# A new order for the transposes of probabilities, the value products and the SiLUs of z in an eight-core decoder kernel

### What does this kernel compute?

```python
h = rmsnorm(x, pre_norm_g[0])
proj = h @ w_in                      # q, k, v for 3 groups x 16 heads x 64, and z
q, k = rope(q), rope(k)
for g, (window, dilation) in enumerate(((128, 1), (512, 4), (2048, 16))):
    o_g, lse_g = dilated_window_attention(q[g], k[g], v[g], dilation, window // dilation)
wts = softmax(lse over g)
o = sum(wts[g] * o_g)
y = (o * silu(z)) @ w_out
x = x + rmsnorm(y, post_norm_g[0])
x = x + (p[0] @ ple_w_proj[0]) * sigmoid(x @ ple_w_gate[0])
```

### Which lines change?

On TensorE the second transpose goes behind projection 4, the first value product behind projection 5, the other transposes behind projections 6 and 7, and the second value product behind projection 8. VectorE takes the first near copy behind chunk 6 instead of ahead of chunk 5. On ScalarE the high part of the pass's fifth weight block moves ahead of the third copy of probabilities. At the end of the last pair the order beside the z projections changes likewise, three SiLUs go between the copies of probabilities, `norm_z(5)` goes ahead of the near copy, and the first product of `mix` does not wait for the last near copy any more (it doesn't write bank_o). No instruction is added or dropped but waits.

```diff
@@ mix @@
                     if n < 2:
                         pe.wait_ge(s_zn, HPAIRS)
-                        pe.wait_ge(s_o, 2 * HPAIRS)
+                        if n == 1:
+                            pe.wait_ge(s_o, 2 * HPAIRS)
@@ tensor, pass of the loop @@
                         transpose(hp - 1, 0)
+                        project(hp, 4)
                         transpose(hp - 1, 1)
-                        project(hp, 4)
+                        project(hp, 5)
                         times_v(hp - 1, 0)
-                        project(hp, 5)
+                        project(hp, 6)
                         transpose(hp - 1, 2)
-                        project(hp, 6)
+                        project(hp, 7)
                         transpose(hp - 1, 3)
-                        project(hp, 7)
-                        times_v(hp - 1, 1)
...
                     project(hp, CV)
+                    if hp > 0:
+                        times_v(hp - 1, 1)
                     project(hp, CV + 1)
@@ tensor, after the loop @@
                 transpose(last, 0)
+                project_z(4)
                 transpose(last, 1)
-                project_z(4)
+                project_z(5)
                 times_v(last, 0)
-                project_z(5)
                 transpose(last, 2)
+                transpose(last, 3)
                 project_z(6)
-                transpose(last, 3)
                 project_z(7)
                 times_v(last, 1)
@@ scalar @@
                     if before:
+                        if not now:
+                            z_silu(0)
+                            z_silu(1)
                         prob_copy(hp - 1, 1)
-                        prob_copy(hp - 1, 2)
                     if now:
                         w.act_hi(act, n + 4)
                     if before:
+                        if not now:
+                            z_silu(2)
+                        prob_copy(hp - 1, 2)
                         prob_copy(hp - 1, 3)
...
-                for hp in range(HPAIRS):
+                for hp in range(3, HPAIRS):
                     z_silu(hp)
@@ vector @@
-                    if hp > 0:
-                        near_copy(hp - 1, 0)
                     for c in range(5, NKQ):
                         turn(hp, c)
                         if c not in KEY_CHUNKS:
                             rotate_queries(hp, c)
+                        if hp > 0 and c == 6:
+                            near_copy(hp - 1, 0)
...
                 norm_z(4)
+                norm_z(5)
                 near_copy(last, 0)
-                for hp in range(5, HPAIRS):
+                for hp in range(6, HPAIRS):
                     norm_z(hp)
                 near_copy(last, 1)
```

### Where does the old version spend its time?

One profiled execution on the slowest core, in us unless ns is written; L12 is line 12 of the kernel. 1 busy time (PEld: TensorE's weight loads), 2 busy tenths in 40 slices (PEclk: granted clock), 3 DMA queues, 4 the chain that ended last, 5 costly groups with the idle time before them and its releaser, 6 DMA issues. The chain is left out here.

```text
span 654.9 us, 12221 instructions; the slowest of 8 cores (643.5 to 654.9 us)
## 1 busy us (share of the span) xinstructions
PE 608.7 (93%) x4652; PEld 569.4 (87%) x4652; DVE 389.9 (60%) x928; ACT 272.2 (42%) x683; POOL 242.9 (37%) x245
## 2 busy tenths in 40 slices
PE   3999999999999998998998998997999998998998
PEld 2589888988988998988988988996789988998988
DVE  4666296396486486577477477460654154998332
ACT  5743125316306306216315325244652323887431
POOL 4358145355364354354444544200000010896010
PEclk9999799999999999999999999997999999999878
DMA  8926023322322412412403403342467964877551
GB/s 245 329 83 194 0 65 103 92 65 82 113 64 69 126 56 73 131 35 94 130 10 120 129 2 112 115 132 94 161 224 216 307 209 126 259 232 218 169 153 32
DMA packets 24777, 84.63 MB, mean 129 GB/s; under 512 B 3056, under 2 KB 4752, under 8 KB 24592
## 3 DMA queue, kind: packets, MB, share of 16 engines
q1 hardware_dynamic: 24384, 83.73, 42.1%
q10 hardware_dynamic: 336, 0.13, 0.1%
HBM read 83.33 MB, written 0.52 MB: 128 GB/s over the span
## 5 line engine op out<-in xcount | busy, mean ns | idle before, releaser
L145 PE MATMUL all_bank_p<-layer_h_hi,all_w_hi 128*128 128x336 f32 (+2 forms) x480 | 166.5, 347 | 11.4 <-DVE layer_h_lo L1037 11.4
L146 PE MATMUL all_bank_p<-layer_h_lo,all_w_hi 128*128 128x336 f32 (+2 forms) x480 | 161.0, 335 | 0.0
L147 PE MATMUL all_bank_p<-layer_h_hi,all_w_lo 128*128 128x336 f32 (+2 forms) x480 | 160.7, 335 | 0.0
L193 POOL TENSOR_TENSOR all_w_lo<-all_w_raw,all_w_hi 128x1024 fp32r<-128x1024 f32 x39 | 92.8, 2379 | 143.8 <-ACT all_w_hi L187 143.8
L145 PEld LDWEIGHTS all_bank_p<-layer_h_hi,all_w_hi 128*128 128x128 f32 x480 | 91.5, 191 | 19.5 <-issue 13.5
L147 PEld LDWEIGHTS all_bank_p<-layer_h_hi,all_w_lo 128*128 128x128 f32 x480 | 91.4, 191 | 6.2
L146 PEld LDWEIGHTS all_bank_p<-layer_h_lo,all_w_hi 128*128 128x128 f32 x480 | 91.6, 191 | 5.2
L765 ACT ACTIVATE at_x_or_values_and_prob<-at_x_or_values_and_prob,at_bias 80x712 f32<-80x712 f32 x32 | 28.5, 892 | 144.2 <-DVE at_bias L995 144.2
L944 DVE TENSOR_TENSOR at_rope_parts_or_mixed<-all_bank_p,all_sin 64x160 f32<-64x160 f32 (+3 forms) x120 | 69.5, 579 | 1.6
L493 PE MATMUL all_bank_p<-all_h_queries,all_w_raw 128*128 128x160 f32 x368 | 54.9, 302 | 0.0
L941 DVE TENSOR_TENSOR at_rope_parts_or_mixed<-all_bank_p,all_cos 128x512 f32<-128x512 f32 (+2 forms) x37 | 27.4, 740 | 45.2 <-PE all_bank_p L147 39.9
(11 more groups left out here) (248 smaller groups left out, 1167.7 us busy)
## 6 DMA issues: line engine op xcount, KB each, us to landing
all_w_raw<-w SPq DMA_DIRECT2D x136, 512.0 KB, 4.9
all_w_raw<-xt SPq DMA_DIRECT2D x8, 512.0 KB, 3.7
at_x_or_values_and_prob<-xk SPq DMA_DIRECT2D x5, 512.0 KB, 9.4
ta_pp_weights<-pw SPq DMA_DIRECT2D x1, 1024.0 KB, 8.8
all_h_queries<-xq SPq DMA_DIRECT2D x1, 640.0 KB, 12.2
all_cos<-xk SPq DMA_DIRECT2D x1, 512.0 KB, 12.6
all_sin<-xk SPq DMA_DIRECT2D x1, 512.0 KB, 14.1
at_deep_prob<-xk SPq DMA_DIRECT2D x1, 512.0 KB, 15.4
```

The source lines that it names most:

```text
L145: pe.matmul(out, lhs[0], rhs[0], start=first, stop=False)
L146: pe.matmul(out, lhs[0], rhs[1], start=False, stop=False)
L147: return pe.matmul(out, lhs[1], rhs[0], start=False, stop=last)
L193: eng.tensor_tensor(self.lo[n % NW][:], self.raw[SPLIT[n] % NRAW][:], f(self.hi[n % NW][:]), ALU.subtract).then_inc(self.s_lo, 1)
```

### What were the times without the change?

| what | value |
|---|---|
| median of 2 runs | 654.56 us (653.5 to 655.61) |
| profiled execution | 656.65 us, span 654.9 us on core 6 |
| spans of the cores | 643.5 to 654.9 us |
| busy on core 6, share of the span | TensorE 93%, weight loads 87%, VectorE 60%, ScalarE 42%, GpSimd 37% |
| 145 to 195 us (second pass with a pair to finish) | TensorE busy 48.09 of 50 us, granted clock 1.00, VectorE 33.00, ScalarE 18.28, GpSimd 23.96; DMA share 0.28 |
| 437.5 to 459 us (end of the last pair) | TensorE busy 15.30 of 21.5 us, granted clock 0.84, ScalarE 11.99 |

### Did it help?

The edit saved 3.3% of the run time.

The changed kernel took **635.06 us** (median of 11 runs), the kernel before beside it 655.77 us (10 runs). The ratio is 0.9669, 95% interval 0.9624 to 0.9714, so 3.3% faster; the prediction had 632 us with a range of 622 to 642. Some runs of each kernel were longer because the cores of one die ran at a lower clock for a long stretch; the ratio leaves them out. The profiled execution took 635.67 us where 656.65 stood before; its slowest core is now core 0.

The account below looks back on a forecast made before the run. The prediction took TensorE's instruction stream plus its holes to bound the kernel; 15.3 us from the loop and 7.5 from the z part make 22.8, so the median 654.56 becomes 631.8, say 632, range 622 to 642.

Parts of the forecast that it names:

- T0 to P9: Loop pass, first transpose of probabilities to chunk 9's projection: 18.19 us instead of 20.38, gaining 2.19 a pass, 15.3 in seven.
- P7: Loop, the projection of chunk 7 on TensorE: priced at 2.28 us ahead of a transpose.
- T3 with P8: Loop, the fourth transpose of probabilities, priced at 0.37 us, and the projection of chunk 8, at 3.24 us.
- the 0.15: Loop, price of a split projection: 0.15 us from its last product's start to where the next would start.
- The 0.08: Loop, added once ahead of chunk 9's projection: first split product after plain ones lasts 0.40 us instead of 0.32.
- The cover of the value product: Loop, first value product behind chunk 5's projection: ScalarE's second copy ends level with TensorE to a few hundredths of a us.
- a takeover by ScalarE: Loop rival: first value product's wait moves behind chunk 5's projection, 1.2 us in seven passes, 8.4 back, 640; chance 0.07.
- The z part: Last pair beside the z projections: mixing starts at 451.4 instead of 458.89, gain 7.5 us, between 6 and 8.
- V0's new wait: Last pair, first value product: waits 1.28 us for ScalarE's table load, two SiLUs and second copy of probabilities.
- The rest moves earlier as a whole: Everything behind the mixing: moves earlier by the full gain of 22.8 us, so the profiled 656.65 becomes 633.9.
- three ways: Tail at clock 0.81: same work, same 8.1 us; same time, 628; stays out, 623.7; chance of absence 0.09.
- the denser stream: Rival in the loop: filled holes bring the lower clock on earlier, making the kernel slower, some 668; chance 0.06.

Follow-up runs that it names:

- the loop alone: Kernel before with only the new order in the head-pair loop, the last pair beside z as before: 649.16 us against 665.15.
- the product put early: Changed kernel with the loop's first value product directly behind the second transpose, ahead of projection 5: 667.41 us against 665.15 of the kernel before.
- the z part alone: Kernel before with only the new order beside z, its SiLUs between copies and the relaxed mixing wait: 657.78 us against 665.15.
- the SiLUs alone: Kernel before with only the three SiLUs moved between the last pair's copies of probabilities: 659.30 us against 659.48, ratio 0.9989.
- the SiLUs behind the second copy: Changed kernel with all three early SiLUs behind the last pair's second copy of probabilities: 627.63 us, ratio 0.9637 to the kernel before.
- the filler: Changed kernel with 10 more products of constants into an unused bank at layer 1's start: 632.82 us, ratio 0.9659 to the kernel before.
- SiLUs behind all copies: Changed kernel with z's SiLUs again behind all four copies of probabilities, TensorE's new order kept: 642.89 us against 659.48 before, ratio 0.9736.
- The changed kernel again: The changed kernel, unaltered, timed once more beside three others on one chip: 633.28 us against 654.01 of the kernel before, ratio 0.9679.
- both edits together: Changed kernel with early SiLUs behind the second copy and 10 constant products at layer 1's start: 632.77 us, ratio 0.9676 to the kernel before.

### Why was the prediction right?

**What bounds the kernel.** That holes in TensorE's stream are on the path and the other engines are not: shown. With the holes filled the mixing moved 22.3 us on the slowest core, where the idle time, the lost overlap and the low clock had been priced at 22.8, and the kernel moved with it, but for 1.5 us of clock behind the mixing.

**The loop.** Forecast 18.19 us from T0 to P9, measured 18.24, in part by errors that cancel. P7 took 2.21 for 2.28, and T3 with P8 3.76 for 3.61. P8's last product starts at 208.10, 0.23 us ahead of V1, where its products follow one another in 0.13: so 0.10 of the 0.15 stands where P8 is now followed by another kind of product. The 0.08 that I had added for such a change ahead of P9 can't be in this distance: it lies in P9's first product (0.42 us for 0.32), and so behind P9's start. A whole pass shows both: 47.98 us, where 47.8 was forecast. It gained 2.03 us over the 50.01 of before, not 2.19 (the passes of before vary between 50.0 and 50.4 us). Over seven passes 15.3 us were forecast and 14.7 measured by the loop alone, so the term was some 4% too large.

**The cover of the value product.** Forecast level with ScalarE to 0.03 us; measured some 0.05 us to spare, by the 0.14 us between the copy's end and the product's start, for 0.09 where it waited. That it came out on the good side was luck as much as working out. The kernel with the product put early shows that it is this copy that releases it. The rival of a takeover by ScalarE is out.

**The z part.** Forecast V0's new wait 1.28 and 13.87 us to the mixing; measured 1.30 and 13.84. The gain of 7.5 us is that of core 6, where the low clock lasted longest before; in the median it is 6.9 (20.8 to 13.9). One table load, no second. The row again shows a load of 1.28 us with the next SiLU right behind it (425.34, 426.64), so the trace stays at odds with the drain that the Trainium skill (ScalarE: Activation LUTs, What ACT_TABLE_LOAD costs) adds to it.

**The rest moves earlier as a whole.** This was the step that failed. Behind the last output product core 5 took 132.4 us instead of 129.4, and the slowest core 138.9 instead of 137.4, by a fall of the clock at the start of layer 1 that the profiled execution of the kernel before did not have. The time missed the forecast by 3 us, and 1.2 of that is the median of before, 655.77 here for 654.56. In the profiled executions 21.0 us came for 22.8: 0.5 is missing ahead of the mixing, most of it the loop's term, 1.5 behind it, the fall, and 0.2 came ahead of the first transpose.

Why the clock falls there is open. The waits ahead of it are as long before as after (0.92 and 1.57 us). Nor is it the change's own: the kernel with the z part alone, whose loop is that of before, had the fall on three cores of eight, the one with the SiLUs alone on six; the changed kernel had it on seven and eight, and the one with the SiLUs behind the second copy on one. With the filler, in two kernels, none of sixteen cores had it. That fits idle time as a condition of the fall; that it is enough by itself is ruled out.

**The low clock of 0.81.** Forecast with three ways; the first, the same work and the same cost, is what the trace shows. It did not come earlier with the denser stream, on any core of the two profiled executions. On two other chips it came earlier, for a time ahead of the loop and again from 480 to 505 us on, on the cores that had it first, with every kernel profiled there, those with the loop of before among them. On one of these chips two cores were at 0.81 inside the loop as well: for some 18 us with the z part alone, whose loop is that of before, and for some 7 us with the new loop alone. So no run shows the denser stream bringing it. That makes the rule of the Trainium skill (TensorE: Matmul & The Clock Gate, the note under Seeing it yourself), to budget 1.95 GHz, no price of this change; in the profiled executions before and after, 0.81 stands on two cores alone, and from 82 and 84 us behind the last output product on.

### What carries over to other kernels?

Where TensorE is busy over 90% and the other engines half, price each block by the distance of the starts, sum the new order with its neighbours' prices and follow each released wait: here that gave the stretch from T0 to P9 to 0.05 us and a whole pass to 0.2. A wait is covered by work moved ahead of it only if its releaser does not move too; ask for both halves, as the SiLUs alone gained 1.7 us of distance and nothing that shows in the time. A fall of the clock can come or stay out in a place that the edit does not touch, so compare stretches by core before blaming the edit.

### What did the runs show of the hardware?

- In the kernel before, a wait of 1.2 to 1.6 us ahead of the first value product, eight times on each core, was never directly followed by a fall of the clock. With the product put early, one of 2.1 to 2.3 us was in 40 of 56 passes. The wait of 3.5 to 4.2 us at the last pair (before, loop alone, SiLUs behind all copies, SiLUs alone) was on each of the eight cores.
- The length of the wait does not decide it alone: waits of 0.92 and 1.57 us at the start of layer 1, with the same instructions around them, were followed by a fall on no core before, and on seven and eight of eight with the change. The cost varies too: 4.64, 4.11, 3.63 and 3.24 us for the same 16 products in four passes in a row. What else decides is open.
- In the profiled executions before and after, a pair of neighbouring cores (6 and 7, then 0 and 1) goes to 0.81 together at the same place of the work, the two others of the die not. The changed kernel again, the filler and both edits together show the same with cores 6 and 7, 4 and 5, 6 and 7.
